# Weight transfers of a decoder layer split between the queues of SyncE and GpSimd

**Trace summary.** How to read it: one execution, slowest core, us unless ns; L and a number is a source line. 1 busy time by engine, 2 the same in 40 slices (tenths; PEclk the granted TensorE clock), 3 DMA queues, 4 the chain that set the end, 5 groups by cost and what they waited for, 6 DMA issues and landing times.

```text
span 337.4 us, 4196 instructions; the slowest of 8 cores (326.2 to 337.4 us)
## 1 busy us (share of the span) xinstructions
PE 278.5 (83%) x1218; PEld 225.3 (67%) x1218; DVE 256.4 (76%) x340; ACT 178.7 (53%) x270; POOL 4.2 (1%) x9
## 2 busy tenths in 40 slices
PE   0130868789999799599999479989999999999995
PEld 0010757578787577368688367778888888888883
DVE  0688599994989974986888577954879679788783
ACT  1441225374939229637560076585758559468550
POOL 1030000000000000000000000000000000000000
PEclk9999999999999899969999968866888888888887
DMA  4999999991399765199199999983899999999101
GB/s 86 291 259 269 280 263 258 289 323 83 124 286 305 283 162 212 41 342 297 54 200 321 231 321 295 361 301 137 234 310 322 314 340 299 324 327 333 66 0 62
DMA packets 41773, 81.00 MB, mean 240 GB/s; under 512 B 1872, under 2 KB 19480, under 8 KB 40728
## 3 DMA queue, kind: packets, MB, share of 16 engines
q1 hardware_dynamic: 41408, 80.03, 77.2%
q0 software_dynamic: 240, 0.68, 1.1%
q10 hardware_dynamic: 104, 0.03, 0.0%
HBM read 80.22 MB, written 0.52 MB: 239 GB/s over the span
## 4 chain that ended last, share of the span: by engine, by line
PE 42%; DVE 21%; DMA 10%; issue 10%; ACT 10%; SPq 4%; DVEq 1%; ACTq 0%
PE ps L443 13%; PE ps L445 13%; PE ps L447 13%; DMA raw<-in_w_ada 7%; ACT ht_f L865 4%; DMA raw<-in_w_out 3%; DVE lo L1086 3%; DVE acc L1172 3%; DVE acc_k L1100 2%; ACT hi L824 2%; DVE wkv_lo L1139 2%; DVE acc L1184 2%; SPq L402 1%; PE ps L767 1%; ACT ht_hi L869 1%
## 5 line engine op out<-in xcount | busy, mean ns | idle before, releaser
L1086 DVE TENSOR_TENSOR lo<-raw,hi 128x1024 fp32r<-128x1024 f32 x86 | 100.9, 1221 | 11.8 <-ACT hi L824 11.7
L824 ACT ACTIVATE hi<-raw 128x1024 fp32r<-128x1024 f32 x86 | 85.4, 1051 | 19.3 <-DMA raw<-in_w_out 18.2
L443 PE MATMUL ps<-wkv_hi,ht_hi 128*128 128x512 f32 x128 | 43.4, 421 | 20.7 <-DVE ht_lo L1145 20.7
L445 PE MATMUL ps<-wkv_lo,ht_hi 128*128 128x512 f32 x128 | 40.8, 401 | 0.0
L443 PEld LDWEIGHTS ps<-wkv_hi,ht_hi 128*128 128x128 f32 x128 | 22.8, 196 | 26.5 <-issue 23.4
L447 PE MATMUL ps<-wkv_hi,ht_lo 128*128 128x512 f32 x128 | 40.2, 396 | 0.0
L443 PE MATMUL ps<-hi,h_hi 128*128 128x512 f32 x64 | 29.3, 458 | 1.3 <-DVE h_lo L1410 1.3
L445 PEld LDWEIGHTS ps<-wkv_lo,ht_hi 128*128 128x128 f32 x128 | 24.9, 194 | 5.6
L445 PE MATMUL ps<-lo,h_hi 128*128 128x512 f32 x64 | 28.3, 443 | 0.0
L447 PEld LDWEIGHTS ps<-wkv_hi,ht_lo 128*128 128x128 f32 x128 | 24.6, 192 | 5.6
L447 PE MATMUL ps<-hi,h_lo 128*128 128x512 f32 x64 | 28.3, 442 | 0.0
(11 more groups left out here) (180 smaller groups left out, 439.3 us busy)
## 6 DMA issues: line engine op xcount, KB each, us to landing
raw<-in_w_mlp SPq DMA_DIRECT2D x32, 1024.0 KB, 13.8
raw<-in_w_ada SPq DMA_DIRECT2D x32, 512.0 KB, 9.5
raw<-in_w_ada SPq DMA_DIRECT2D x8, 1024.0 KB, 10.8
raw<-in_w_in SPq DMA_DIRECT2D x7, 1024.0 KB, 11.6
wkv_f<-in_w_in SPq DMA_DIRECT2D x8, 512.0 KB, 8.6
stg<-x_later SPq DMA_DIRECT2D x5, 512.0 KB, 8.3
raw<-in_w_out SPq DMA_DIRECT2D x4, 512.0 KB, 10.9
raw<-in_w_out SPq DMA_DIRECT2D x2, 1024.0 KB, 12.2
```

Source lines behind the costliest of these rows:

```text
L443: pe.matmul(b, thi, w, start=first, stop=False)
L445: pe.matmul(b, thi, w, start=False, stop=False)
L824: act.activation(hi_half(n), raw_half(n), ACT.Copy).then_inc(s_whi, 1)
L1086: dve.tensor_tensor(lo_half(n), raw_half(n), hi_half(n).bitcast(F32), ALU.subtract).then_inc(s_wlo, 1)
```

**Old kernel.**

| what | value |
|---|---|
| median of 3 runs | 341.0 us (337.8 to 342.93) |
| profiled execution | 339.22 us, span of its slowest core 337.4 us |
| busy: PE / DVE / ACT / POOL | 278.5 / 256.4 / 178.7 / 4.2 us |
| DMA | 81.00 MB, mean 240 GB/s |
| chain that ended last | PE 42%, DVE 21%, DMA 10%, issue 10%, ACT 10%, SyncE's queue 4% |

**Task.**

```python
def hybrid_layer(x, c, w_ada, b_ada, w_in, w_out, w_mlp1, w_mlp2, ...):
    shift1, scale1, gate1, shift2, scale2, gate2 = split(silu(c) @ w_ada + b_ada, 6)
    h = rms_norm(x) * norm1_g * (1 + scale1) + shift1
    q, k, v, rq, rk, rv, rg = split(h @ w_in)
    a = sliding_window_attention_with_sinks(q, k, v)       # 128-blocks, window 128
    r = multiscale_retention(rq, rk, rv, rg)               # needs all earlier blocks
    x = x + gate1 * (concat(a, r) @ w_out)
    h2 = rms_norm(x) * norm2_g * (1 + scale2) + shift2
    return x + gate2 * (square(relu(h2 @ w_mlp1)) @ w_mlp2)
```

**Patch.** The tiles of `wkv` are issued by GpSimd: the first two after the constants, each further tile when the block of `w_ada` before it has landed. Of `MIXED` GpSimd issues every second unit, beginning with the first, and of the units of `w_out` and the MLP every second, beginning with the second; SyncE issues the others, and the blocks of `w_ada` of the first stage. A second set of semaphores counts what GpSimd's queue has loaded into each slot. Slots, sizes, the waits on slots and the work of the other engines are as before.

```diff
+POOLS = MIXED[::2] + WEIGHTS[8::2]
+BY_POOL = [_u in POOLS for _u in STREAM]
...
+        s_rawp = [sem(f"raw_loaded_by_pool_{i}") for i in range(RAW_EARLY + RAW_LATE)]
...
+        def loaded_sem(u):
+
+            return (s_rawp if BY_POOL[UNIT[u]] else s_raw)[RAW_SLOT[UNIT[u]]]
...
-            load(("mod1", 0))
+            load(sp, ("mod1", 0))
             for k in range(KT):
-                sp.dma_start(wkv_f[:, k, :], w_in_k[:, k, COL_RKV:COL_RKV + D]).then_inc(s_wkv[k], 16)
                 for ahead in ((1, 2) if k == 0 else (k + 2,)):
                     if ahead < KT:
-                        load(("mod1", ahead))
+                        load(sp, ("mod1", ahead))
                 if k in (2, 4):
                     load_x(3 + k // 4)
-            load(("kv", 0))
+            load(sp, ("kv", 0))
             for n, u in enumerate(MIXED):
-                load(u)
+                if n % 2:
+                    load(sp, u)
...
-            for u in WEIGHTS[7:]:
-                load(u)
+            for u in WEIGHTS[7::2]:
+                load(sp, u)
...
             pool.dma_start(cst[:, C_DIST:], consts[:, C_DIST:]).then_inc(s_misc, 16)
+            for k in range(2):
+                load_wkv(pool, k)
             pool.wait_ge(s_ss, 1)
             pool.memset(acc1[:, :], 0.0).then_inc(s_gz, 1)
...
             pool.dma_start(acc1[0:1, D:2 * D], b_ada[:, 5 * D:6 * D]).then_inc(s_brow, 16)
+            for k in range(2, KT):
+                wait_raw(pool, ("mod1", k - 1))
+                load_wkv(pool, k)
+            for u in POOLS:
+                load(pool, u)
```

More of the change, by code:

```diff
@@ L92, in transfers @@
     return 2 if u[0] in ("mod1", "gate") or u in (("out", 0), ("out", 1)) else 1
+POOLS = MIXED[::2] + WEIGHTS[8::2]
+BY_POOL = [_u in POOLS for _u in STREAM]
 LOADED = []
 for _n, _u in enumerate(STREAM):
-    LOADED.append(16 * sum(transfers(STREAM[_m]) for _m in range(_n + 1) if RAW_SLOT[_m] == RAW_SLOT[_n]))
+    LOADED.append(16 * sum(transfers(STREAM[_m]) for _m in range(_n + 1)
+                           if RAW_SLOT[_m] == RAW_SLOT[_n] and BY_POOL[_m] == BY_POOL[_n]))
 MOD1_STEPS = KT + 1
@@ L319, in hi_half @@
             return hi_slot[HI_SLOT[n]][:, :]
+        def loaded_sem(u):
+            return (s_rawp if BY_POOL[UNIT[u]] else s_raw)[RAW_SLOT[UNIT[u]]]
         def wait_raw(eng, u):
-            eng.wait_ge(s_raw[RAW_SLOT[UNIT[u]]], LOADED[UNIT[u]])
+            eng.wait_ge(loaded_sem(u), LOADED[UNIT[u]])
         def added_done(s):
@@ L334, in down_done, with load @@
             return 2 * WEIGHTS.index(("down", 2 * b + 1)) + 2
+        w_in_k = w_in[0].rearrange("(k p) n -> p k n", p=P)
+        w_ada_k = w_ada[0].rearrange("(k p) n -> p k n", p=P)
+        w_out_a = w_out[0][0:NQ * HEAD, :].rearrange("(g k d) n -> g d k n", g=NKV, k=GQA)
+        w_out_r = w_out[0].rearrange("(k p) n -> p k n", p=P)
+        w1_k = w_mlp1[0].rearrange("(k p) n -> p k n", p=P)
+        w2_k = w_mlp2[0].rearrange("(k p) n -> p k n", p=P)
+        def load(eng, u):
+            n = UNIT[u]
+            name, i = u
+            before = RAW_BEFORE[n]
+            if before is not None:
+                user, j = STREAM[before]
+                if user == "mod1":
+                    eng.wait_ge(s_acck, MOD1_STEPS * j + KT)
+                elif user == "mod2":
+                    eng.wait_ge(s_acc0, j + 1)
+                elif user == "gate":
+                    eng.wait_ge(s_acc1, j + 1)
+                else:
+                    eng.wait_ge(s_used, 2 * WEIGHTS.index((user, j)) + 2)
+            elif RAW_SLOT[n] >= RAW_EARLY:
+                eng.wait_ge(s_block, BLOCKS)
+            dst, done = raw[RAW_SLOT[n]], loaded_sem(u)
+            whole = dst[:, :, :].rearrange("p a b -> p (a b)")
+            if name == "mod1":
+                for j in range(2):
+                    eng.dma_start(whole.rearrange("p (r j n) -> p r j n", r=KT, j=2)[:, :, j, :],
+                                 w_ada_k[:, :, j * D + i * P:j * D + (i + 1) * P]).then_inc(done, 16)
+            elif name == "mod2":
+                eng.dma_start(whole, w_ada[0, cols(i), 3 * D:5 * D]).then_inc(done, 16)
+            elif name == "gate":
+                eng.dma_start(dst[:, 0, :], w_ada[0, cols(i), 2 * D:3 * D]).then_inc(done, 16)
+                eng.dma_start(dst[:, 1, :], w_ada[0, cols(i), 5 * D:6 * D]).then_inc(done, 16)
+            elif name == "kv":
+                eng.dma_start(whole.rearrange("p (k n) -> p k n", k=KT), w_in_k[:, :, COL_KV:COL_KV + 2 * P]).then_inc(done, 16)
+            elif name in ("q", "rq", "rg"):
+                col = {"q": COL_Q, "rq": COL_RQ, "rg": COL_RG}[name]
+                eng.dma_start(whole.rearrange("p (k n) -> p k n", k=4),
+                             w_in_k[:, 4 * i:4 * i + 4, col:col + HALF]).then_inc(done, 16)
+            elif name == "out" and i < 2:
+                for g in range(NKV):
+                    eng.dma_start(dst[g * HEAD:(g + 1) * HEAD, :, :], w_out_a[g][:, 2 * i:2 * i + 2, :]).then_inc(done, 16)
+            elif name == "out":
+                eng.dma_start(dst[:, :, :], w_out_r[:, 2 * i:2 * i + 2, :]).then_inc(done, 16)
+            elif name == "up":
+                b, part = divmod(i, 2)
+                eng.dma_start(whole.rearrange("p (k n) -> p k n", k=4),
+                             w1_k[:, 4 * part:4 * part + 4, cols(b, HALF)]).then_inc(done, 16)
+            else:
+                eng.dma_start(dst[:, :, :], w2_k[:, 2 * i:2 * i + 2, :]).then_inc(done, 16)
@@ L337, in _, with load_wkv @@
+        def load_wkv(eng, k):
+            eng.dma_start(wkv_f[:, k, :], w_in_k[:, k, COL_RKV:COL_RKV + D]).then_inc(s_wkv[k], 16)
         @block.sync
         def _(sp):
[L339 to L343, removed]
@@ L344, in _ @@
-            w2_k = w_mlp2[0].rearrange("(k p) n -> p k n", p=P)
             def load_x(s):
@@ L349, in load_x @@
                 sp.dma_start(stg[:, s % 2, :, :], xt_later[s - FIRST]).then_inc(s_x[s % 2], 16)
[L351 to L394, removed]
```

**Outcome.** Slower: a run takes 3.6% more time than it did.

The kernel became slower: 351.48 us (median of 4 runs, 349.19 to 354.12) against 341.96 us (4 runs, 337.8 to 342.93), a ratio of 1.0358 with a 95% interval of 1.0209 to 1.0508. The profiled execution took 351.52 us, and its slowest core has a span of 349.8 us.

What follows compares the result with a forecast made beforehand. The prediction took full DMA engines, then VectorE, to bound the first stage, full DMA engines 182 to 226 us, and TensorE the MLP. Sum: 341.0 - 2 (first stage) + 1 (middle) + 0 (MLP) = 340.0 us, range 331 to 354 us.

Steps and rivals of the forecast that it cites:

- First stage: Start of the kernel: with line 402 off SyncE, the next `w_ada` block goes out up to 4.26 us earlier; 2 us gained.
- The middle: Gains little; from 182 to 226 us the DMA engines are full at 312 GB/s, so two queues only reorder landings: 1 us lost.
- The `w_out` wait: At 182 us: the 11.35 us wait begins only when VectorE has released the slot; another queue does not release it earlier.
- The MLP: TensorE busy 107.00 of 111.40 us; a transfer landing a little later or earlier leaves the end unchanged: 0 us.
- The strongest way to slower: GpSimd's software queue at 1.62% per MB against 0.96%: 9 us in first stage, some 15 us from 182 to 226; less likely.

**Why the prediction was wrong.**

The forecast was 340.0 us, a little faster than before; the kernel took 351.48 us against 341.96 us. The main cause: a second queue lets transfers that are needed late take DMA bandwidth from transfers that are needed now. One list had kept them behind. In the profiled execution the first stage ends 8.65 us later (72.7 to 81.35 us, medians of eight cores), and the middle, from there to the last row of `w_ada` for the gates, is 2.35 us longer by the median and some 5 us on four cores. With one 1 MB transfer of GpSimd, and those behind it, held back, the first stage ended 4.5 us earlier (medians of cores 0 to 3).

- **First stage: 2 us gained. This step failed.** It held that SyncE, rid of a transfer that took it 4.26 us to issue, issues the next block of `w_ada` earlier, and that the block then lands earlier, the bytes being the same and the engines full. The block landed later. On core 1 SyncE began to issue its first half at 5.90 us instead of 10.89 but spent 5.41 us on that, so the second half went out at 11.36 us (before 11.37). VectorE then waited 3.66 us for this block (before 0.52) and 5.01 us for the eighth (before none), as GpSimd's transfers were in flight beside them. Holding one GpSimd unit of 1 MB, and those behind it, until the eighth block had landed took the second of these waits to 0.35 us and brought the end of the stage from 81.35 to 76.85 us (medians of cores 0 to 3). With the 512 KB tiles of `wkv` back on SyncE as well, it was 73.3 us.
- **The middle: two queues only reorder the landings, 1 us lost. This step failed in its weight and its place.** Reordering is the harm, and it struck around 150 us, not from 182 us on. The last input block, issued by SyncE, shared the engines with two units of GpSimd that are used later (on core 0 from 178.7 us on). On four cores ScalarE waited 12.9 to 14.6 us for that block (before 5.2 to 9.1 on the eight cores) and the middle took 119.3 to 121.6 us, against 113.8 to 115.8 us on the others. Holding the first of those units until the block had landed brought its wait to 5.1 to 7.0 us on every core, with the first stage repaired too. That this saved time in the whole kernel is not shown.
- **The `w_out` wait: not released earlier by another queue. Right.** It was 11.35 us in the chain before and 12.79 us after.
- **The MLP: 0 us, as TensorE is busy there whatever lands. Near in size, by luck; the reason did not hold.** First to last squaring took 82.8 instead of 85.7 us, so part of the loss came back. Before, TensorE was busy all through that stretch on six cores, at a granted clock of 0.81; the other two, at 1.00, took 81.6 and 81.8 us and already waited 8.8 and 16.3 us for weights. After, the granted clock was 0.96 to 1.00 on all eight, TensorE was busy 90% to 96% of the stretch, and ScalarE waited 7.5 to 17.9 us for weights of the MLP. The split of these weights is not needed for such waits: with the MLP's units all on SyncE's queue and only the tiles on GpSimd's, they were 9.9 to 18.2 us at a clock of 0.96 to 1.00. Why the clock was higher is open.
- **The strongest way to slower: the software queue costs more per MB. The direction was right, the mechanism wrong.** It took 0.91% of the engines' span per MB, the other queue 0.94%, and the two together kept the engines busy for 262 us, the queues of before for 264 us. The price of 1.62% read before came from 0.68 MB. The two amounts worked out from it, 9 and 15 us, also add up to 364 us on top of the forecast of 340.0, where some 360 was written.

The Trainium skill, page "DMA: Bandwidth & Descriptors", section "Queues, rings and completion order", says that each DMA engine takes turns between the queues it has work for, a packet at a time. The trace shows that the two queues shared the engines: between 52 and 71 us GpSimd's queue had 34.0% of the engines of core 1 while the older block, on the other queue, was still landing. How the turns fell, the runs here do not show.

Open: why the last input block lands late on four cores only (from 150 to 167 us core 0 moved 236 GB/s and core 1 306, and on core 1 the block landed in 8.0 us beside the same two units). It is one core of each pair 0 and 1, 2 and 3, 4 and 5, 6 and 7, in the changed kernel and in the three runs that split the later units without holding a unit for this block. Open too is what of the last half per cent over before, with both units held and the tiles back, is real. That the queue is GpSimd's and not another hardware queue was not separated; no run gave ScalarE's queue the transfers.

**What to carry to other kernels.**

A single list of transfers is a priority order, and here, with full DMA engines, it was worth more than time saved on issuing. Before splitting it over queues, mark in the trace each transfer whose landing ends a wait, and look which later-needed transfer of the other queue can run beside it; hold that one until the urgent one has landed. Time saved on issuing is a gain only if the landing moves; here SyncE spent it on its next issue.

**What was not expected of the hardware.**

The software queue was not dearer: 0.91% of the engines per MB, and 13.5 us to land 1 MB of the MLP by the median, where SyncE's units beside it took 19.8 us (13.8 us on the profile's core of before, when SyncE issued all). GpSimd spent 0.53 to 0.78 us on issuing a unit, and 28.7 us busy in all.
